# Moving the residual transposes ahead of the output projection and reordering the block's last VectorE work

### Which function is being tuned?

```python
# h_res: 16 meta tokens and the first block's output; y_a..y_d: the branches' outputs
gts = jax.nn.sigmoid(gl + gate_bias[i]).reshape(b_, l_, N_BRANCH, D_MODEL)
m = (gts[:, :, 0] * y_a + gts[:, :, 1] * y_b + gts[:, :, 2] * y_c + gts[:, :, 3] * y_d)
h_res = h_res + rms_norm_2(m @ w_o[i], post_norm_g[i])
return h_res[:, N_META:]
```

### What does the change do?

Five things change. The eight `xt` transposes run before the first `fo` tile is opened, and no longer between the steps of the projection. In each mix round the low part of the previous round's sum moves behind the first branch product, and the third `split_lo` moves from behind the first branch to behind the second. The last `split_lo` of all runs before the final work on the output. The final work multiplies the `fo` bank by the reciprocal root and by the gain in one instruction and adds the residual in another; for the left half that addition is made by GpSimd. The output is stored in four transfers of 512 KB, and no longer in eight of 256 KB.

```diff
--- before.py
+++ after.py
@@ -1236,15 +1236,12 @@
                 for b in range(4):
                     y_late(m, b)
 
-            def turn_x():
-
-                for b in range(4):
-                    for half in range(2):
-                        o = open_tile(pe, "xt", b, half)
-                        for c in range(4):
-                            last = tr(o[:, c * P:(c + 1) * P], xT[:, 4 * half + c, b * P:(b + 1) * P], ident)
-                        last.then_inc(*fill("xt", b, half))
-
+            for b in range(4):
+                for half in range(2):
+                    o = open_tile(pe, "xt", b, half)
+                    for c in range(4):
+                        last = tr(o[:, c * P:(c + 1) * P], xT[:, 4 * half + c, b * P:(b + 1) * P], ident)
+                    last.then_inc(*fill("xt", b, half))
             for half in range(2):
                 fo = [open_tile(pe, "fo", b, half, hold=True) for b in range(4)]
                 for kp in range(2):
@@ -1260,8 +1257,6 @@
                                           start=kp + k + i == 0, stop=kp == 1 and k == 3 and i == 2)
                         last.then_inc(*(fill("fo", b, half) if kp else signal("fo_part", half, b)))
                     last_tile_of[f"wo{half}{kp}"] = ("fo", 3, half)
-                    if half + kp == 0:
-                        turn_x()
 
         @block.sync
         def _(sp):
@@ -1301,12 +1296,11 @@
                     for c0, n, src in parts:
                         sp.dma_start(dst[:, :, c0:c0 + n], src).then_inc(sem(f"loaded{i % NS}"), 16)
             for b in range(4):
-                for half in range(2):
-                    c = slice(512 * half, 512 * half + 512)
-                    sp.wait_ge(*done("fin", b, half))
-                    sp.dma_start(out[0].rearrange("(b p) f -> b p f", p=P)[b][:, c], fin[b][:, c]).then_inc(sem("stored"), 16)
-
-            sp.wait_ge(sem("stored"), 16 * 8)
+                sp.wait_ge(*done("fin_left", b))
+                sp.wait_ge(*done("fin_right", b))
+                sp.dma_start(out[0].rearrange("(b p) f -> b p f", p=P)[b], fin[b]).then_inc(sem("stored"), 16)
+
+            sp.wait_ge(sem("stored"), 16 * 4)
 
         @block.gpsimd
         def _(pool):
@@ -1407,6 +1401,12 @@
 
             pool.wait_ge(*done("m", 0))
             pool.dma_start(post[:, :], a["post_norm_g_2"].broadcast_to([P, D])).then_inc(sem("ld_post"), 16)
+
+            for b in range(4):
+                pool.wait_ge(*copied("xt", b, 0))
+                pool.wait_ge(*copied("fo", b, 0))
+                f = fin[b][:, 0:512]
+                nc.gpsimd.tensor_tensor(f, f, xtok[:, b, 0:512], ALU.add).then_inc(*signal("fin_left", b))
 
         @block.scalar
         def _(act):
@@ -2595,7 +2595,6 @@
             for m in range(2, KD):
                 if m > 2:
                     split_lo()
-                    lo_part("m", (m - 1,), mix_split[:, 1, m - 1, :], mix_sum[(m - 1) % 2], mix_split[:, 0, m - 1, :])
                 split_lo()
                 if m == 2:
                     for m1 in range(2):
@@ -2618,8 +2617,10 @@
                     if b:
                         tt(mix_sum[m % 2], mix_sum[m % 2], dst, ALU.add).then_inc(*(signal("gadd", m, b) if b < 3 else signal("macc", m)))
                         dve.wait_ge(*(done("gadd", m, b) if b < 3 else done("macc", m)))
-                    if b == 0:
+                    if b == 1:
                         split_lo()
+                    if b == 0 and m > 2:
+                        lo_part("m", (m - 1,), mix_split[:, 1, m - 1, :], mix_sum[(m - 1) % 2], mix_split[:, 0, m - 1, :])
                 if m == 2:
                     for m1 in range(2):
                         dve.wait_ge(*done("m_hi", m1))
@@ -2628,31 +2629,25 @@
             split_lo()
             lo_part("m", (KD - 1,), mix_split[:, 1, KD - 1, :], mix_sum[(KD - 1) % 2], mix_split[:, 0, KD - 1, :])
             split_lo()
+            split_lo()
+
             dve.wait_ge(*arrived("post"))
-
-            def weighted(b, half):
-
-                dve.wait_ge(*done("fss", b, half))
-                c = slice(512 * half, 512 * half + 512)
-                tt(fin[b][:, c], bank("fo", b, half)[:, :], post[:, c], ALU.mult).then_inc(*read("fo", b, half))
-
             for b in range(4):
-                weighted(b, 0)
-            split_lo()
-            for b in range(4):
+                for half in range(2):
+                    dve.wait_ge(*copied("xt", b, half))
                 dve.wait_ge(*done("fss", b, 1))
                 tt(fss[:, 2 * b:2 * b + 1], fss[:, 2 * b:2 * b + 1], fss[:, 2 * b + 1:2 * b + 2], ALU.add)\
                     .then_inc(*signal("ftot", b))
-                weighted(b, 1)
                 dve.wait_ge(*done("froot", b))
                 link(v.reciprocal(frs[:, 4 + b:5 + b], frs[:, b:b + 1]))
                 for half in range(2):
                     c = slice(512 * half, 512 * half + 512)
-                    dve.wait_ge(*copied("xt", b, half))
-                    dve.wait_ge(*copied("fo", b, half))
                     f = fin[b][:, c]
-                    stt(out=f, in0=f, scalar=frs[:, 4 + b:5 + b], in1=xtok[:, b, c], op0=ALU.mult, op1=ALU.add)\
-                        .then_inc(*signal("fin", b, half))
+                    stt(out=f, in0=bank("fo", b, half)[:, :], scalar=frs[:, 4 + b:5 + b], in1=post[:, c],
+                        op0=ALU.mult, op1=ALU.mult).then_inc(*read("fo", b, half))
+                    if half:
+                        dve.wait_ge(*copied("fo", b, half))
+                        tt(f, f, xtok[:, b, c], ALU.add).then_inc(*signal("fin_right", b))
 
     return counted
```

### What did one profiled run look like?

The page is one execution under the profiler, slowest core; times in us unless marked ns, Lnnn a source line. Parts: engine busy times, 40 slices in busy tenths (PEclk is TensorE's granted clock), DMA queues, the critical chain, the costliest instruction groups (busy, mean ns, idle before and its releaser), DMA issues.

```text
span 1317.3 us, 20643 instructions
## 1 busy us (share of the span) xinstructions
PE 1260.6 (96%) x8732; PEld 1022.0 (78%) x8732; DVE 702.8 (53%) x1066; ACT 498.2 (38%) x820; POOL 106.2 (8%) x119
## 2 busy tenths in 40 slices
PE   2899999999998999999999989999999999999998
PEld 2577878889877888888888889888566668888886
DVE  4699879644466443332333576765734335433334
ACT  4533543664236222212222342223445553222232
POOL 4000005511010000000000100000012210000000
PEclk9899999999999999999999999999999999999999
DMA  8656611002022534233322433324022013433221
GB/s 300 221 192 197 224 64 35 3 4 67 2 64 75 181 95 137 73 113 127 96 72 61 124 105 95 98 57 96 17 76 68 9 37 95 121 102 98 84 65 64
DMA packets 150954, 125.61 MB, mean 95 GB/s; under 512 B 16984, under 2 KB 134513, under 8 KB 150736
## 3 DMA queue, kind: packets, MB, share of 16 engines
q1 hardware_dynamic: 147888, 119.88, 30.2%
q10 hardware_dynamic: 1744, 2.36, 0.5%
q0 software_dynamic: 1232, 2.07, 0.5%
HBM read 122.20 MB, written 2.10 MB: 94 GB/s over the span
## 4 chain that ended last, share of the span: by engine, by line
PE 88%; DVE 5%; ACT 4%; DMA 2%; issue 1%; POOL 0%; ACTq 0%; DVEq 0%
PE bank L578 53%; PE bank L819 7%; PE bank L671 4%; PE bank L1226 4%; PE bank L1259 3%; PE bank L1197 3%; PE bank L1122 2%; PE bank L1150 2%; DMA arena<-in_meta_tokens_dram 1%; PE bank L968 1%; PE bank L1097 1%; DVE wlo L1964 1%; PE bank L1169 1%; ACT whi L1448 1%; PE bank L769 1%
## 5 line engine op out<-in xcount | busy, mean ns | idle before, releaser
L578 PE MATMUL bank<-hsplit,whi 128*128 128x512 f32 (+1 forms) x1872 | 552.7, 379 | 5.1 <-DVE wlo L1964 5.1
L578 PEld LDWEIGHTS bank<-hsplit,whi 128*128 128x128 f32 x1872 | 342.1, 188 | 78.2 <-issue 12.8
L578 PE MATMUL bank<-hsplit,wlo 128*128 128x512 f32 (+1 forms) x936 | 353.0, 377 | 0.0
L1964 DVE TENSOR_TENSOR wlo<-ring,whi 128x2048 fp32r<-128x2048 f32 (+4 forms) x97 | 196.8, 2029 | 186.0 <-ACT whi L1448 185.7
L1448 ACT ACTIVATE whi<-ring 128x2048 fp32r<-128x2048 f32 (+4 forms) x97 | 165.1, 1702 | 128.2 <-DVE xT L2320 52.9
L578 PEld LDWEIGHTS bank<-hsplit,wlo 128*128 128x128 f32 x936 | 176.2, 188 | 33.2
L578 PE MATMUL bank<-a_split,whi 128*128 128x512 f32 x340 | 104.6, 389 | 0.0
L578 PEld LDWEIGHTS bank<-a_split,whi 128*128 128x128 f32 x340 | 63.8, 188 | 13.2
L578 PE MATMUL bank<-a_split,wlo 128*128 128x512 f32 x170 | 66.1, 389 | 0.0
L1993 DVE SCALAR_TENSOR_TENSOR post<-ring,small,post 128x512 f32<-128x512 f32 x77 | 57.9, 752 | 3.2 <-DMA ring<-in_w_ada_dram 0.5
L1405 POOL TENSOR_TENSOR arena<-arena,small 128x144 f32<-128x144 f32 (+3 forms) x32 | 29.3, 915 | 269.3 <-DVE small L2560 269.3
(11 more groups left out here) (433 smaller groups left out, 1808.0 us busy)
## 6 DMA issues: line engine op xcount, KB each, us to landing
ring<-in_w_ada_dram SPq DMA_DIRECT2D x24, 1024.0 KB, 5.5
ring<-in_w_in_dram SPq DMA_DIRECT2D x22, 1024.0 KB, 5.3
ring<-in_w_in_dram SPq DMA_DIRECT2D x34, 512.0 KB, 5.0
ring<-in_w_gate_dram SPq DMA_DIRECT2D x11, 1024.0 KB, 5.3
ring<-in_w_up_dram SPq DMA_DIRECT2D x11, 1024.0 KB, 5.3
ring<-in_w_down_dram SPq DMA_DIRECT2D x8, 768.0 KB, 4.8
ring<-in_w_down_dram SPq DMA_DIRECT2D x8, 640.0 KB, 4.3
ring<-in_w_out_dram SPq DMA_DIRECT2D x4, 1024.0 KB, 5.4
```

The lines of the kernel that those rows point to most:

```text
L578: last = mm(o[0:m, 0:n], w[:, k, c0:c0 + m], rhs(s, k), start=k + i == 0, stop=k == kn - 1 and i == 2)
L1964: split_lo = splitter(dve, None, lambda lo, src, hi: tt(lo, src, hi, ALU.subtract))
```

### What were the times without the change?

| | before |
|---|---|
| median of 3 runs | 1317.28 us (1316.18 to 1319.06) |
| profiled execution, its own time | 1319.06 us |
| span in the trace | 1317.3 us |
| TensorE busy (matmul) | 1260.6 us, 96% |
| VectorE busy | 702.8 us, 53% |
| ScalarE busy | 498.2 us, 38% |
| GpSimd busy | 106.2 us, 8% |
| share of the chain that ended last: TensorE / VectorE / ScalarE / DMA | 88% / 5% / 4% / 2% |

### What did the forecast say?

TensorE was taken to run without a gap from the first mix round to the projection's end, so lateness of VectorE and ScalarE adds time: 5.5 + 3.1 + 3.2, about 11.7 us, giving 1329 us, between 1325 and 1333.

### Faster or slower?

Run time went up by 1.4%.

The changed kernel takes 1336.8 us (median of 4 runs, 1334.17 to 1337.78) against 1316.73 us for the kernel before in the same comparison. The ratio is 1.0143, 95% interval 1.0124 to 1.0164: slower by 1.4%, or 18.8 us at that ratio. That is not the ratio of the two medians, which lie 20.1 us apart: the record holds 13 runs of the changed kernel, from 1331.74 to 1339.51 us. The forecast was 1329 us, at most 1333.

A forecast was written before the change was run, and what follows sets the result against it.

The forecast's parts named there:

- three places: Where VectorE and ScalarE become late: mix rounds 5.5 us, start of the projection 3.1 us, the end 3.2 us.
- GpSimd's addition: In the final work on the output: hides behind VectorE's own work, so nothing was added for it.
- The mix rounds: Rounds 2 to 6: next gate panel's low part ends about 1.1 us after TensorE wants it; five stalls, 5.5 us.
- The start of the projection: Transposes fill eight banks; four copied after round 7's sum; projection starts near 1271.2 instead of 1268.1, 3.1 us.
- The end: After the projection: VectorE needs 2.9 us a block, ending near 1316.9 instead of 1314.7; with the larger store, 3.2 us.
- the estimate of the store: At the end: the last store, 512 KB instead of 256 KB, takes 1 us more.

### Why was the prediction right in direction and too low in size?

The prediction said that TensorE had no slack to hide a late VectorE or ScalarE, that the change makes them late in three places, and that this costs 11.7 us. The three places were right (TensorE was not wholly without a gap there: the trace of the kernel before has one of 0.24 us, and so has that of the changed kernel, 0.23). The loss was 18.8 us (ratio 1.0143, 1.0124 to 1.0164). Three terms were put at nothing: the restart of TensorE and its half clock, which come with the waits, and GpSimd's addition, which slows VectorE's.

The main cause is TensorE waiting in five mix rounds (7.5 us). Next come one wait ahead of the projection with half clock behind it (6.2 us together) and a longer end on VectorE (4.75 us, the store in it). These sizes are from one trace of each kernel, whose spans differ by 17.7 us with a start that was 0.8 us earlier. With the next gate panel's low part made as early as before, ScalarE's copies ahead of its wait, the final work and the stores as before, and the transposes left ahead of the projection, the kernel took 1319.7 us, ratio to before 1.0009 (0.9995 to 1.0024).

- The mix rounds. The step was: the low part of the next gate panel (the remainder that VectorE makes of a weight panel, without which TensorE may not start on it) ends about 1.1 us after TensorE wants it, five times, 5.5 us. The low part did end 1.14 us late (1241.86 against 1240.72 in round 6). But a round grew by 1.50 us (29.07 to 30.57). The term was sized by the lateness alone: 0.14 us more passed until the first matmul, and the gate tiles behind the gap took 22.48 us where they took 22.26 in an unbroken stream. This restart of 0.36 us, five times, is 1.8 us that the sum did not hold. With only that low part put back behind the first branch the round took 29.07 us.
- The start of the projection. The step was: four banks must be copied after round 7's sum, 3.1 us. Measured, 3.35 us: 2.94 us without a matmul, and transposes that took 0.4 us longer, 0.18 of it a wait for a bank. With ScalarE's copies ahead of its wait for that sum the gap fell from 2.94 to 0.32 us.
- What failed here is that the sum ended with the wait. TensorE came out of it at half clock: the granted clock was 0.50 for 5.7 us and 13 projection matmuls that took about 0.43 us each, not 0.227. The first 156 matmuls took 38.3 us, and 35.6 with the gap at 0.32 us, so the clock behind the gap cost about 2.7 us, nearly as much as the gap itself. The Trainium skill says in "TensorE: Matmul & The Clock Gate", Part 1, that the throttled state is the default and that activity releases it; the trace agrees, with 1.00 in the transposes, 0.50 behind the gap and 1.00 again from 1283.8 us on. Each of the three traces with a gap of 1.93 us or more at this place has the fall; whether every execution of the changed kernel has it is not shown, as the last section tells.
- The end. The step was: VectorE needs 2.9 us a block, because GpSimd's addition hides behind its own work. A block took 3.37 us. GpSimd's addition did not hide: VectorE's addition of 128x512 took 1.26 to 1.30 us beside it, and 0.69 us in the mix rounds. With GpSimd adding 8 columns and not 512, VectorE's took 0.69 us, the block 2.77, and VectorE was done 2.34 us sooner. That was the largest miss in this term, and the estimate of the store (1 us) was too high: from VectorE's last instruction to the end it went from 2.57 to 3.17 us, 0.6 more. The Trainium skill states in "SBUF — State Buffer", Who interferes with whom, that a VectorE instruction with two SBUF inputs contends with a GpSimd instruction that reads SBUF, and that one with at most one, outside certain fast modes, does not. The trace agrees: the products, with one tensor from PSUM and one from SBUF, took 1.41 us for two whether GpSimd had 512 columns or 8 to add beside them; the addition, with both inputs in SBUF, nearly doubled.
- Moving the transposes, the visible core of the change, costs 0.7 us where ScalarE's copies do not wait for round 7's sum; the transposes take 3.49 us in either place. In the changed kernel the copies did wait, so the move put them, and all that they wait for, in front of TensorE: even with the mix rounds back at 29.07 us the gap was 1.93 us.

### What carries over to other kernels?

Where one engine has no idle time, look at each input that it takes next and ask what its producer does first: here VectorE's piece of 2.3 us was moved from behind the first branch's product to behind the second's, whose tile is full 2.7 us later, and nothing of TensorE's own work had changed. Price a new wait with what follows it, the restart (0.36 us here) and, on TensorE, the clock at which it may come back (2.7 us here). Before handing work to GpSimd, look at what VectorE does beside it: here the addition that was handed over cost VectorE's own addition, with both inputs in SBUF, 0.6 us of the 0.69 that it saved.

### What did the runs show of the hardware that had not been expected?

- A gap of 2.94 us without a matmul, right behind transposes at a granted clock of 1.00, brought the clock to 0.50 for 5.7 us; with a gap of 1.93 us at the same place it fell too, 1.0 us after the matmuls had begun again, and stood at 0.51 for 3.3 us. The gaps of up to 1.3 us in the five rounds cost none: the granted clock is 1.00 in each of them. With gaps of 0.32 and 0.72 us in front of the projection it stayed at 1.00.
- A gap of one length does not cost clock in every execution. Early in the program, ahead of all that the change touches, TensorE waits 2.96 us for a low part in each trace. The windows of this gap and of the matmuls behind it, first in the kernel before, then in the changed kernel:

```profile
369.60:372.60 3.00, 0.04 (x2) 0.06 (x1) 2.47 (x3) 0.50 (x1) 0.00 (x0) 1.00 0.00 0
372.60:376.00 3.40, 3.40 (x15) 2.84 (x16) 2.08 (x3) 1.25 (x2) 1.30 (x1) 1.00 0.71 204
```
```profile
372.70:375.70 3.00, 0.04 (x1) 0.03 (x1) 2.48 (x3) 0.53 (x1) 0.00 (x0) 1.00 0.00 0
375.70:379.10 3.40, 3.40 (x8) 2.63 (x9) 2.09 (x3) 1.25 (x2) 1.28 (x1) 0.53 0.72 205
```

  The clock stays at 1.00 in the one and falls to 0.53 in the other; the traces of the four experiments show the fall as well. A wait of 1.13 us, about 27 us later, was followed by a clock of 0.50 in the trace of the kernel with only the low part put back, and by 1.00 in that of the changed kernel. So the 2.7 us at the start of the projection are what the clock cost in the traces read here, and not a price that each run must pay.
- VectorE's addition that began 0.54 us after GpSimd's (1320.50 and 1319.96) ended 0.55 us after it (1321.80 and 1321.25), as the trace dates the two. Alone it takes 0.69 us, so by estimate it did only a fifth of its work in the 0.75 us beside GpSimd: it nearly waited for GpSimd to be done.
